# Two-layer recurrent and pooling network on eight cores: other orders of loads, casts and slots

## The edit

The plan is reordered and several buffers change place. The weight casts get three load buffers (the cast runs two steps behind its load, the store three), and there is one per own chunk instead of three per two. J2 is split so that the gate sums of the group before stand between its halves; the key and value stores are issued one chunk later; the weighted keys (KW) are made ahead of the state step. The own half's chunks use two load buffers instead of three. The residual x is loaded straight into hbuf, behind the store of the block before, and the next block's x into buffers of its own (x0, and parts of h1T). The mixer's K and HT steps are moved, and for chunks below 4 it uses more PSUM banks. In layer 1 the final norm of the block before is moved from between the means into the first MLP matmuls, with a scale buffer and three output buffers of its own, and the reload of h is split by column tile.

```diff
@@ plan
     for f in range(8):
-        P += [("A", f)] + after.get(f, []) + cast(3)
+        P += [("A", f)] + after.get(f, []) + cast(3 if f < 5 else 2)
...
         for idx, c in enumerate(groups[j]):
-            P += [("J2", c, n)] + X(n + 2)
+            P += [("J2a", c, n)]
+            if j > 2 and idx < 2:
+                P += [("Gc", j - 1)] if idx == 0 else [("Gb", j - 1)]
+            P += [("J2b", c, n)] + X(n + 2) + [("kvst", before)]
...
-            P += cast(1 if idx % 2 else 2)
+            P += states(2 if len(ready) + len(weighted) > 3 else 1)
+            P += cast(1)
+        P += [("Gs", j)]
...
+    P += [("xl", 0, c) for c in range(8)] + [("xr", 0, m) for m in range(8)]
     P += [("xm", 0, c) for c in range(8)]
@@ mixer
+    out = [[("K", 4 * i), ("kw", 4 * i)]]
...
-        a = [[("K", c)], [("S", c)]]
+        out.append([("S", c)])
...
+        if ch + 1 < n:
+            out.append([("K", c + 1), ("kw", c + 1)])
+        out.append([("OB", c), ("HN", i, c)])
@@ l0
+        if i + 2 < NBLK:
+            moved[-1] = [("xl", i + 2, c) for c in range(8)]
+        for m in range(8):
+            moved.setdefault(min(m + 1, 7), []).append(("xr", i + 1, m))
@@ l1
-    P = [("mean", b, m) for m in range(4)]
-    if b > 0:
-        P += [("nsum", "fin", 1, b - 1)] + [("fin", b - 1, c) for c in range(8)]
-    P += [("mean", b, m) for m in range(4, 8)]
+    P = [("mean", b, m) for m in range(8)]
...
+        if m == 4 and b > 0:
+            P += [("nsum", "fin", 1, b - 1)]
...
+    for c in range(8):
+        if b > 0:
+            fill += [[("fin", b - 1, c)]]
+        if 2 <= b + 2 < NBLK:
+            fill[-1:] = [fill[-1] + [("hl", b + 2, c)]] if fill else [[("hl", b + 2, c)]]
@@ buffers
-        cast_f = sbs(2, 1024, F32)
+        cast_f = sbs(3, 1024, F32)
...
-        xf = sbs(3, 1024, F32)
+        xf = sbs(2, 1024, F32)
...
-        xs = sbs(4, TW, F32)
+        xs = sbs(2, TW, F32)
...
+        xst = [at_off(h1_off + 1056 * (20 + 2 * i), TW, F32) for i in range(6)]
...
-        ost = rd
+        ost = [cast_f[0][:, 0:512], cast_f[0][:, 512:1024], cast_f[1][:, 0:512]]
+        rvf = cast_f[1][:, 512:1024]
@@ GpSimd
             def cast(n):
-                k = n - 1
+                k = n - 2
@@ VectorE
+            def KW(c):
...
+                dve.tensor_tensor(heads(kwo[c % 2]), heads(ko[c % 8]), w_all[:, c, 1, :].unsqueeze(2).to_broadcast([128, 4, 128]), ALU.mult
+                                  ).then_inc(dve_sb.tick(("kw", c)))
...
-                dve.tensor_tensor(wide(hbuf[:, m, :], T), of(("wout", i, m)), wide(xs[n % 4], T), ALU.add
+                dve.wait_ge(*xr_in[m].at(("xr", i, m)))
+                dve.tensor_tensor(wide(hbuf[:, m, :], T), of(("wout", i, m)), wide(hbuf[:, m, :], T), ALU.add
@@ SyncE
             def xr(i, m):
-                xs_load(("xr", i, m), width(i))
+                T = width(i)
+                if i == 0:
+                    sp.wait_ge(*psum_full.at(("v1", 0)))
+                else:
+                    sp.wait_ge(*h_out[m].at(("h", i - 1, m)))
+                sp.dma_start(out=hbuf[:, m, 0:T], in_=xT[:, m, i * 512:i * 512 + T]).then_inc(xr_in[m].tick(("xr", i, m)), 16)
```

More of the change, by code:

```diff
@@ L112, in cast @@
         for _ in range(n):
-            if state["cast"] < len(CASTS) + 2:
+            if state["cast"] < len(CASTS) + 3:
                 out.append(("cast", state["cast"]))
@@ L118, in plan @@
     order = list(range(NOWN, NCH)) + [c for g in own_groups() for c in g]
-    nx = {c: n for n, c in enumerate(order)}
     def X(n):
@@ L132, in plan @@
     n = NOTH
-    P += [("G1s",), ("J2", 32, n)] + X(n + 2) + [("G1c",)]
+    P += [("G1s",), ("J2a", 32, n), ("J2b", 32, n)] + X(n + 2) + [("G1c",)]
     n += 1
     side = [[("G1m",)], [("G1b",)], [("G1n",)], [("Gs", 0)] + [("Gs", 1)]]
+    before = 32
     for c in groups[1]:
-        P += [("J2", c, n)] + X(n + 2) + side.pop(0)
+        P += [("J2a", c, n), ("J2b", c, n)] + X(n + 2) + [("kvst", before)] + side.pop(0)
+        before = c
         n += 1
@@ L141, in plan, with states @@
     for f in range(8):
-        P += [("A", f)] + after.get(f, []) + cast(3)
+        P += [("A", f)] + after.get(f, []) + cast(3 if f < 5 else 2)
     P += [("Cst",)]
-    todo = [32] + groups[1]
+    ready, weighted, stored = [32] + groups[1], [], []
+    def states(k):
+        out = []
+        for _ in range(k):
+            if weighted:
+                c = weighted.pop(0)
+                out += [("ST", c)]
+                stored.append(c)
+            while len(weighted) < 2 and ready:
+                weighted.append(ready.pop(0))
+                out += [("KW", weighted[-1])]
+        return out
@@ L145, in plan @@
+    P += states(1)
     for j in range(2, 9):
         for idx, c in enumerate(groups[j]):
-            P += [("J2", c, n)] + X(n + 2)
-            n += 1
-            for _ in range(2 if len(todo) > 4 else 1):
-                if todo:
-                    P += [("ST", todo.pop(0))]
-            P += cast(1 if idx % 2 else 2)
[L153 to L156, removed]
+            P += [("J2a", c, n)]
+            if j > 2 and idx < 2:
+                P += [("Gc", j - 1)] if idx == 0 else [("Gb", j - 1)]
+            P += [("J2b", c, n)] + X(n + 2) + [("kvst", before)]
+            before = c
+            n += 1
+            if j > 2 and idx == 0:
+                P += [("Gt", j - 1)]
+            if j > 2 and idx == 1:
+                ready += groups[j - 1]
+            P += states(2 if len(ready) + len(weighted) > 3 else 1)
+            P += cast(1)
+        P += [("Gs", j)]
@@ L157, in plan @@
+    P += [("kvst", before), ("mixinit",), ("ring0",)]
+    P += [("xl", 0, c) for c in range(8)] + [("xr", 0, m) for m in range(8)]
     P += [("xm", 0, c) for c in range(8)]
-    P += [("Gs", 8), ("Gc", 8), ("Gt", 8)]
+    P += [("Gc", 8)] + states(2) + [("Gt", 8)]
+    ready += groups[8]
     qo0 = qo(0)
-    tail = [[("Gb", 8)]] + [[("ST", c)] + cast(1) for c in todo] + [[("fwd",)]] + [[("kv", 0)], [("wm", 0)]]
+    tail = [[("Gb", 8)]]
+    while ready or weighted:
+        tail += [states(1) + cast(1)]
@@ L161, in plan @@
+    tail += [[("fwd",)]] + [[("kv", 0)], [("wm", 0)]]
     P += spread(qo0, tail)
-    P += cast(4)
-    m0 = [s for s in mixer(0)]
-    P += [s for g in m0 for s in (g + cast(1))]
+    P += cast(5)
+    for g in mixer(0):
+        P += g + cast(1)
+    P += [("xl", 1, c) for c in range(8)]
     for i in range(NBLK):
         P += l0(i, cast)
-    P += cast(10)
+    assert state["cast"] == len(CASTS) + 3, state
     for b in range(NBLK):
@@ L220, in ple_tiles @@
         out.append(("pw", l, b, m - 2))
-    return out + [("pw", l, b, 6), ("pw", l, b, 7)]
+        out += moved.get(m - 2, [])
+        if m == 2:
+            out += mixed
+    for m in (6, 7):
+        out += [("pw", l, b, m)] + moved.get(m, [])
+    return out
 def l0(i, cast):
     P = []
-    for m in range(4):
-        P += [("xr", i, m)]
     for m in range(8):
@@ L231, in l0 @@
         P += [("wout", i, m)]
-        if m + 4 < 8:
-            P += [("xr", i, m + 4)]
     w1, w2 = mlp_tiles(0, i)
-    head = w1[:6] + [("nsum", "mlp", 0, i)] + w1[6:8]
+    mixed, moved = [], {}
     if i + 1 < NBLK:
-        head = spread(head, [[("xm", i + 1, c)] for c in range(8)])
-        P += head + spread(qo(i + 1), [[("kv", 4 * i + 4)], [("wm", 4 * i + 4)]] + [cast(1) for _ in range(4)])
+        head = w1[:6] + [("nsum", "mlp", 0, i)] + w1[6:10]
+        P += spread(head, [[("xm", i + 1, c)] for c in range(8)])
+        P += spread(qo(i + 1), [[("kv", 4 * i + 4)], [("wm", 4 * i + 4)]] + [cast(1) for _ in range(4)])
         fill = mixer(i + 1)
-        fill = [g + cast(1 if k % 3 == 0 else 0) for k, g in enumerate(fill)]
+        mixed = [s for g in fill[-1:] for s in g]
+        fill = [g + cast(1 if k % 3 == 0 else 0) for k, g in enumerate(fill[:-1])]
         fill[2] = fill[2] + [("p", 0, i)]
+        P += spread(w1[10:] + w2, fill)
+        if i + 2 < NBLK:
+            moved[-1] = [("xl", i + 2, c) for c in range(8)]
+        for m in range(8):
+            moved.setdefault(min(m + 1, 7), []).append(("xr", i + 1, m))
     else:
-        P += spread(head, [])
+        P += spread(w1[:6] + [("nsum", "mlp", 0, i)] + w1[6:10], [])
         fuse = []
@@ L248, in l0 @@
                 fuse.append([("slab", "pr%d" % n), step] if t == 0 else [step])
[L249 to L257, removed]
+        fill = [[("p", 0, i), ("grpload",)] + [("hl", b, c) for b in range(2) for c in range(8)]]
+        fill += [[("an", 0, c)] for c in range(8)] + a_tiles(0) + [[("an", 1, c)] for c in range(8)]
+        P += spread(w1[10:], fill) + spread(w2, fuse + a_tiles(1))
+    return P + spread(ple_tiles(0, i, mixed, moved), [])
 def a_tiles(b):
@@ L279, in l1 @@
         P += [("po", b, m)]
+        if m == 4 and b > 0:
+            P += [("nsum", "fin", 1, b - 1)]
     w1, w2 = mlp_tiles(1, b)
-    fill = [[("p", 1, b)]]
+    fill = []
```

(91 more changed lines are left out.)

197 lines of the change are left out of this document (104 added, 93 removed).

## The computation

```python
def reference(x, p, ...):            # x [4, 8192, 1024], f32
    h = x
    for i in range(2):
        xn = rmsnorm(h, norm_mix[i])
        # i == 0: mlstm_mixer, a gated state over chunks of 128 tokens, run forward and backward,
        #         4 heads, dk 128, dv 256, then head norm, sigmoid(o) gate, @ w_out
        # i == 1: pool_mixer, windowed means of (xn @ w_in) minus itself, grouped matmul, @ w_out
        h = h + mix
        h = h + square(relu(rmsnorm(h, norm_mlp[i]) @ w1)) @ w2      # d_ff 4096
        gate = sigmoid(rmsnorm(h, norm_ple[i]) @ ple_gate_w[i] + ple_gate_b[i])
        h = h + gate * (p[i] @ ple_w[i])
    return rmsnorm(h, norm_final)
```

## Baseline

| | before |
|---|---|
| median of 3 runs | 4175.62 us (4170.36 to 4221.53) |
| profiled execution | 4167.24 us, span 4165.7 us (core 2; cores 4132.3 to 4165.7) |
| TensorE busy | 3345.8 us, 80% of the span; mean granted clock of core 2 0.893 |
| VectorE, ScalarE, GpSimd busy | 1679.1, 1275.9, 884.2 us |
| DMA | 708.92 MB, mean 170 GB/s |

### Its profile

How to read it: one execution, slowest core, us unless ns; L and a number is a source line. 1 busy time by engine, 2 the same in 40 slices (tenths; PEclk the granted TensorE clock), 3 DMA queues, 4 the chain that set the end, 5 groups by cost and what they waited for, 6 DMA issues and landing times.

```text
span 4165.7 us, 63820 instructions; the slowest of 8 cores (4132.3 to 4165.7 us)
## 1 busy us (share of the span) xinstructions
PE 3345.8 (80%) x17724; PEld 1636.4 (39%) x17724; DVE 1679.1 (40%) x3176; ACT 1275.9 (31%) x2520; POOL 884.2 (21%) x824
## 2 busy tenths in 40 slices
PE   6756565359788888979887888898989898898987
PEld 3423332224343343434343446543434343343433
DVE  3413333324444343434343443345353534445353
ACT  4313332323232323233323323233232323233232
POOL 3232111432221223122221111021111211111011
PEclk9877877579899898989899999998989899898988
DMA  8676655886676758484856355453544435353432
GB/s 234 176 192 168 174 158 164 225 192 216 167 212 177 210 155 225 168 229 157 209 179 159 132 132 175 165 184 125 177 147 151 148 122 177 123 176 123 176 127 101
DMA packets 197202, 708.92 MB, mean 170 GB/s; under 512 B 22032, under 2 KB 30608, under 8 KB 150288
## 3 DMA queue, kind: packets, MB, share of 16 engines
q1 hardware_dynamic: 195728, 702.74, 56.6%
q10 hardware_dynamic: 1152, 2.10, 0.1%
HBM read 600.22 MB, written 104.53 MB: 169 GB/s over the span
## 4 chain that ended last, share of the span: by engine, by line
PE 60%; DMA 17%; DVE 9%; issue 6%; ACT 4%; POOL 2%; SPq 1%; DVEq 0%; ACTq 0%; POOLq 0%
PE ps L599 44%; PE ps L643 8%; DMA sb<-wslab 7%; DMA sb<-xT 7%; PE ps L601 3%; DMA out<-sb 1%; DVE sb L1571 1%; DVE sb L1543 1%; ACT sb L1079 1%; DVE sb L1541 1%; DVE sb L1461 1%; DVE sb L1475 1%; DVE sb L1531 1%; PE ps L802 1%; PE ps L655 1%
## 5 line engine op out<-in xcount | busy, mean ns | idle before, releaser
L599 PE MATMUL ps<-sb 128*128 128x512 bf16 x10140 | 2356.8, 392 | 291.3 <-DVE sb L1566 114.8
L599 PEld LDWEIGHTS ps<-sb 128*128 128x128 bf16 x10140 | 1005.8, 100 | 1551.1 <-issue 500.8
L1502 DVE TENSOR_SCALAR sb<-ps 128x512 f32<-128x512 f32 (+1 forms) x512 | 350.3, 691 | 683.7 <-PE ps L599 632.0
L1105 ACT ACTIVATE sb<-sb 128x512 f32<-128x512 f32 (+2 forms) x343 | 212.3, 619 | 1091.6 <-DVE sb L1519 575.5
L643 PE MATMUL ps<-sb 128*128 128x512 bf16 (+1 forms) x2608 | 521.0, 357 | 4.2 <-DVE sb L1517 2.0
L1142 ACT ACTIVATE sb<-sb 128x512 bf16<-128x512 f32 (+1 forms) x512 | 320.0, 629 | 559.6 <-DVE sb L1502 558.8
L1694 POOL TENSOR_TENSOR sb<-sb 128x512 f32<-128x512 f32 (+2 forms) x196 | 246.9, 1260 | 605.6 <-ACT sb L1105 602.2
L643 PEld LDWEIGHTS ps<-sb 128*128 128x128 bf16 x2608 | 228.1, 102 | 272.2 <-issue 60.7
L1639 POOL CAST sb<-sb 128x1024 bf16<-128x1024 f32 x152 | 158.4, 1042 | 580.3 <-DMA sb<-wslab 580.1
L1517 DVE TENSOR_TENSOR sb<-ps,sb 128x512 f32<-128x512 f32 (+1 forms) x128 | 88.5, 691 | 469.8 <-PE ps L599 385.0
L1691 POOL TENSOR_TENSOR sb<-sb 128x512 f32<-128x512 f32 (+2 forms) x49 | 63.2, 1290 | 975.5 <-ACT sb L1105 975.5
(11 more groups left out here) (183 smaller groups left out, 2547.4 us busy)
## 6 DMA issues: line engine op xcount, KB each, us to landing
sb<-wscr SPq DMA_DIRECT2D x364, 1024.0 KB, 5.5
sb<-wslab SPq DMA_DIRECT2D x180, 512.0 KB, 6.9
wscr<-sb SPq DMA_DIRECT2D x180, 256.0 KB, 5.9
sb<-x SPq DMA_DIRECT2D x64, 512.0 KB, 4.9
sb<-xT SPq DMA_DIRECT2D x112, 256.0 KB, 9.8
sb<-hscr SPq DMA_DIRECT2D x8, 2048.0 KB, 13.8
out<-sb SPq DMA_DIRECT2D x64, 256.0 KB, 2.0
hscr<-sb SPq DMA_DIRECT2D x56, 256.0 KB, 2.6
```

The costliest lines, as they stand in the source:

```text
L599: return pe.matmul(PS[0:M, b, 0:T], lhsT=lhsT, rhs=rhs[:, 0:T], start=start, stop=stop)
L1105: act.activation(sqt[c % 2][:, 0:T], src, AF.Square).then_inc(act_sb.tick(("sq",) + key + (c,)))
L1502: dve.tensor_scalar(wide(rt[n % 2], T), of(key), 0.0, None, ALU.max).then_inc(dve_free.tick(key))
```

## Measured

Run time went down by 5.5%.

The changed kernel took 3967.38 us in the median of its runs (3933.71 us the lowest), beside 4194.26 us for the kernel before. The ratio of the two is 0.9453, 95% interval 0.9351 to 0.9555. The profiled execution took 3965.12 us. Disturbed executions, in which one die ran at a lower clock, are left out of the ratios; where an experiment had few undisturbed ones, its profiled execution is given.

What follows compares the result with a forecast made beforehand. TensorE was taken to bound the kernel from layer 0 on, badly fed before that and at two seams of every block; 200 + 135 + 30 + 70 = 435 us off 4175.62 gave about 3740 us, range 3600 to 3900.

Steps and rivals of the forecast that it cites:

- the opening: 0 to 1000 us: gaps from casts, chunks and weighted keys mostly closed, 105 + 35 + 60 us, together 200 us gained.
- layer 0: Eight blocks: 135 us from loads taken off the seams and 30 us from the reordered mixer.
- layer 1: Eight blocks: final norm moved away from the means, 10 us in each of seven blocks, 70 us gained.
- The chunk stage: Opening, own half's chunks: load buffers, fewer casts, earlier weighted keys and moved gate sums cut TensorE's waits, 105 us.
- The casts and the first mixer: Opening: 35 us gained on the casts during A and 60 us on the first mixer.
- The seams of layer 0: Turns between blocks: residual and next input loaded ahead leave TensorE as the bound, about 17 us a block, 135 us.
- The mixer's new order: Layer 0's mixer, reordered: perhaps 4 us gained in each block, 30 us in all.
- a few microseconds a block: Layer 0: cost that may remain because each residual load must follow the store of the same buffer.

## Review

### Why the prediction was right in direction and wrong in size

The forecast was 3740 us, from savings of 200 us in the opening, 165 in layer 0 and 70 in layer 1. Measured were 3967.38 beside 4194.26 us, a ratio of 0.9453 (0.9351 to 0.9555). The main cause of the gain is that two stages lost waits of TensorE: the stage that forms the own half's chunks went from 425 to 293 us, and layer 1 from 1465 to 1354 us (medians of the cores). The main cause of the shortfall is that layer 0 went from 1512 to 1533 us, or from 1806 to 1810 with the turn to layer 1, where 165 us of gain were forecast. TensorE's waits at its seams fell by 70 us on core 4 and others in it rose by 94, for the load of the keys, the gated output, the input of the MLP, GpSimd's weighted keys and a slab; with the residual's reloads left out, each of which waits for a store, it was 87 us shorter. The opening gave 137 of its 200 us, layer 1 gave 41 more than its 70.

- **The chunk stage: the size was right, the reason only in part.** The forecast gave 105 us to it, by three load buffers, fewer casts beside the chunks, and keys weighted earlier; it gained 132. With the old number of casts alone the stage took 348 us, so their number is worth 55 us. With the old order of weighted keys and gate sums alone it took 336 us and TensorE's wait for the keys was back at 61.1 us, so the order is worth about 40 (37 on the cores whose clock was not lowered). With two load buffers instead of three it took 295, and the kernel 0.9446 of the time before: the third buffer is worth nothing. Some 37 us are not accounted for, and with one of its three causes idle, that 105 came as near to 132 as it did is in part luck.
- **The casts and the first mixer: the step that failed was to count a deeper load buffer as a shorter wait.** The forecast gave 35 us to the casts beside the product over the other half and 60 to the first mixer. Up to the end of that product 10 us were gained. The first mixer gave 17 (115 to 98), but the stretch between the last chunk and it grew by 19 (82 to 101), so nothing was left (219 to 218). A cast needs a load buffer and an output buffer. There are still two output buffers, and the store of one is issued a step behind its cast. GpSimd's casts waited 580.1 us for loads before, 769.2 us for stores after, and 771.7 us for loads with two load buffers in the new order. That this wait is what still holds the first mixer was argued, not tested, and why the stretch ahead of it grew stays open.
- **The seams of layer 0: the step that failed was "loaded ahead ... they leave a seam bound by TensorE", 135 us.** The next block's input did come early: TensorE's waits for it (57 us on core 4) went, and those at the output projection fell from 49.2 to 37.0. The residual was to be loaded ahead, but its buffer is the one that the block before is stored from, so each reload waits for its store, on the queue that issues everything else. A seam of core 4 shows four stores of 6.49, 10.90, 6.32 and 6.71 us and a reload of 5.83 on the chain; SyncE waited 142.4 us for such stores over the layer. With the reloads left out (the old content is added instead) layer 0 took 1445 us, 87 less. The forecast named this chain and priced it at "a few microseconds a block"; over the seven seams it was about 12 each (11 if the lowered clock is allowed for). Moving the burst of eight other loads away from ahead of the stores did not help: 1542 us.
- **The mixer's new order: forecast 30 us of gain, and it was a loss.** The next chunk's keys are transposed one step earlier, while their load is issued one step later. TensorE's 72.6 us of waits for key copies became 94.3 us of waits for the load (core 4). With the transposes put back behind the backward output the kernel took 0.9327 of the time before (0.9238 to 0.9415), and layer 0 1499 us; those waits fell to 56.4 us. Untouched copies of that stage lay between 1507 and 1546 us, so the loss is likely, some 30 us, and not sharply measured.
- **The casts moved into layer 0 were priced at nothing.** Leaving out 64 of the cast pieces shortened layer 0 by 80 us, 1.25 us each. The 17 pieces taken out of the opening mostly went there: about 20 us by that price (an estimate); putting them back made layer 0 38 us shorter, in one execution. So the 55 us that fewer casts gave to the chunks are for a good part not a gain of the kernel.
- **Layer 1: right in mechanism, too small in size.** The forecast expected about half of the 114.8 us that TensorE waited for pooling copies to remain (the other half is 57 us), and took 70 us. All of it went, the granted clock of the stage rose from 0.93 to 0.97, and the stage gained 111 us. With the final norm back between the means it took 1428 us and the wait was back at 85.2: 74 us come from its place. The remaining 37 were not isolated.
- **A lowered clock in part of layer 0 was not foreseen.** Six cores of the profiled execution ran 121 to 160 us of layer 0 at a granted clock of 0.81; before the change no piece at that level was longer than about 15 us. If the work of these stretches went with the clock, they cost 23 to 30 us on each of these cores (an estimate), 11 us of the median; with that taken off, layer 0 still gained nothing.

The Trainium skill says in "DMA: Bandwidth & Descriptors", "Anatomy of one DMA — SWDGE (gpsimd) path", that DMA engines do not wait on semaphores, but the issuing sequencer does before it dispatches. The trace agrees: over layer 0 of core 4 the 142.4 us of waits for stores are SyncE's, and slab loads stand behind them. The same section puts a DMA at about 2.0 us plus its bytes at 436 GB/s, by a fit for the GpSimd path; for 256 KB that is an estimate of 2.6 us. The stores of h, issued by SyncE, took 2.6 us in the median before (2.0 the shortest) and 6.0 us after, so the estimate is near the median of the kernel before and far below that of the kernel after.

### What to carry to other kernels

Before a load is moved ahead, ask what frees its target. If that is a store that has only just been issued, the load is not ahead but one link further down a chain, and on a queue that runs in order everything behind it pays as well. Where a step needs an input and an output buffer, look at both: here a third input buffer beside two output buffers gave nothing, and the wait only changed its name. When a consumer is moved earlier, move its load by as much or leave it where it is. And when work is moved out of a stage, price it in the stage that receives it.

### What was not expected of the hardware

- The same stores of 256 KB took 2.6 us to land in one order and 6.0 us in the other, with the same bytes in all (708.92 and 708.93 MB), while the mean DMA rate rose only from 170 to 179 GB/s.
- The spans of the eight cores differ by 33 us in the profiled execution before and by 90 us after, but these runs do not show it to be an effect of the change: over fifteen executions before they differ by 16 to 116 us (median 59), and over three after by 64 to 90 us.
- Core 0 had a stretch of dense work, 1820 to 1900 us after the change, in which TensorE was busy 20.00 us of every 20 at a granted clock of 0.81, which is neither of its two levels of 1.2 and 2.4 GHz. On its chain, 32 matmuls took 8.42 us there instead of 6.93 us. In the 40 us ahead of it TensorE was busy for 15.61 and 15.27 us of 20 at 0.71.

```profile
1820.00:1840.00 20.00, 20.00 (x101) 9.51 (x100) 11.25 (x19) 7.09 (x18) 7.30 (x7) 0.81 0.53 178
```

- Core 0 was not alone. In that execution six cores had 121 to 160 us in one piece at 0.81, all in layer 0: cores 0 and 1 from 1812 and 1784 us on, 2 and 3 from 2027 and 1988, 6 and 7 from 1954 and 1978, two neighbours each time. Before the change the longest such piece was 15 us. Of the experiments' profiled executions, only the one with the old order of the chunk stage shows any, up to 27 us, on cores 2 and 3. What kept the clock down, no run shows.
